# A feed-forward's second product over pairs of token tiles by Strassen's seven products

## The edit

Two token tiles (A1, A2) and the two halves of the contraction make a 2 x 2 matrix of blocks; w2 of the group is cut into 2 x 2 blocks of 128 x 512 likewise. Where before eight block products were computed for a pair (24 matmuls), now seven are (21), with Winograd's sums: DVE makes the four sums of the gated blocks (S1 to S4) and the four of w2 (T1 to T4) in each group, and ACT and DVE split all seven blocks of either side. Products 0, 1 and 2 go into two of the outputs each: DVE adds each of them from PSUM to one residual block, and ACT copies products 0 to 3 to SBUF, from where GpSimd adds them to a second one (`x2[:, 512:D]`). The copies have two buffers. DVE may read a bank of products 0 to 2 only after ACT's copy, and PE takes a bank again after both. Before the first group GpSimd changes the residuals to differences of blocks, and in the last group GpSimd (pairs 0 to 2) and DVE (pair 3) change them back. There is one staging buffer for weights instead of two. The pairs are spread over the group: pair 3 of the group before lies between hidden steps 1 and 2, pair 0 after step 4, pairs 1 and 2 back to back after step 5. The sample tokens keep eight matmuls in a group. The order of the final tiles is another.

```diff
-OUT_TILES = [0, 1, 2, 3, 4, 5, 8, 6, 7]
-FINAL_TILES = [0, 1, 2, 3, 4, 5, 6, 8, 7]
+FINAL_TILES = [3, 0, 4, 1, 5, 2, 8, 7, 6]
+PAIRS = [(0, 3), (1, 4), (2, 5), (6, 7)]
+PRODUCTS = [(A11, B11), (S1, T1), (S3, T3), (S2, T2), (A12, B21), (A22, T4), (S4, B22)]
+ADDED = [(0, 0, 0), (1, 1, 0), (2, 0, 1), (4, 0, 0), (5, 1, 0), (6, 0, 1)]
+PAIR_PE, PAIR_DVE, PAIR_ACT = 7, 6, 4
...
+        y_copy = con[:, 0:1024].rearrange("p (s t) -> p s t", s=2)
...
+            pool.wait_ge(xn_done, tiles_before(N_STAGES))
+            for x1, x2 in pairs:
+                nc.gpsimd.tensor_tensor(x2[:, 0:512], x2[:, 512:D], x2[:, 0:512], ALU.subtract).then_inc(xt_done, 1)
+                nc.gpsimd.tensor_tensor(x1[:, 512:D], x2[:, 512:D], x1[:, 512:D], ALU.subtract).then_inc(xt_done, 1)
+
+            def add_copies(i, p, at, first=False):
+                x = pairs[p][1][:, 512:D]
+                for m in range(4):
+                    pool.wait_ge(y_act, i * Y_ACT + (at + m + 1))
+                    if not (first and m == 0):
+                        pool.wait_ge(y_pool, i * Y_ACT + (at + m))
+                    nc.gpsimd.tensor_tensor(x, y_copy[:, m % 2, :], x, ALU.add).then_inc(y_pool, 1)
...
+            def copies(i, act_at, pe_at, first=False, products=range(4)):
+
+                for j in products:
+                    act.wait_ge(y_pe, i * Y_PE + (pe_at + j + 1))
+                    if not (first and j < 2):
+                        act.wait_ge(y_pool, i * Y_ACT + (act_at + j - 1))
+                    nc.scalar.activation(y_copy[:, j % 2, :], ps[:, bank_of(pe_at, j), :], ACT.Copy).then_inc(y_act, 1)
...
+                copies(i, 0, 0, first)
+                if not last:
+                    split_w1(i)
+                    silu(i, 5)
+                    for p in (1, 2):
+                        copies(i, p * PAIR_ACT, p * PAIR_PE)
+                    split_w3(i)
+                    blocks_hi(i, 5)
...
+            def sums_of(i, cols, count):
+
+                g = [g_all[:, b, cols] for b in range(7)]
+                add(g[S1], g[A21], g[A22], ALU.add, gc_done)
+                dve.wait_ge(gc_done, i * 8 + (count + 1))
+                add(g[S2], g[S1], g[A11], ALU.subtract, gc_done)
+                dve.wait_ge(gc_done, i * 8 + (count + 2))
+                add(g[S4], g[S2], g[A12], ALU.subtract, gc_done)
+                dve.wait_ge(gc_done, i * 8 + (count + 3))
...
+            def add_pair(i, p, pe_at, dve_at, act_at):
+                tiles = [x_res[:, PLACE[t], :] for t in PAIRS[p]]
+                for m, (j, e, q) in enumerate(ADDED):
+                    if m < 3:
+
+                        dve.wait_ge(y_act, i * Y_ACT + (act_at + j + 1))
+                    else:
+                        dve.wait_ge(y_pe, i * Y_PE + (pe_at + j + 1))
+
+                        dve.wait_ge(y_dve, i * Y_DVE + (dve_at + m - 2))
+                    x = tiles[e][:, 512 * q:512 * (q + 1)]
+                    nc.vector.tensor_tensor(x, ps[:, bank_of(pe_at, j), :], x, ALU.add).then_inc(y_dve, 1)
...
+            def second_part(i):
+                w2_sums(i)
+                gate_step(i, 2)
+                w2_lows(i)
+                gate_step(i, 3)
+                gate_step(i, 4)
+                add_pair(i, 0, 0, 0, 0)
+
+            def next_weights(i):
+                lo_of(0, raw0, i * 3 + (F0_UNIT + 4))
+                for p in (1, 2):
+                    add_pair(i, p, p * PAIR_PE, p * PAIR_DVE, p * PAIR_ACT)
+                lo_of(1, raw0, i * 3 + (F0_UNIT + 5))
+                gate_step(i, 5)
...
+            add_pair(end, 3, 3 * PAIR_PE + 2, 3 * PAIR_DVE + 2, 3 * PAIR_ACT)
+            dve.wait_ge(y_pool, GROUPS * Y_ACT)
+            x1, x2 = (x_res[:, PLACE[t], :] for t in PAIRS[3])
+            for n, (x, q) in enumerate(((x2, 0), (x1, 1))):
+                x = x[:, 512 * q:512 * (q + 1)]
+                dve.wait_ge(y_dve, end * Y_DVE + 3 * PAIR_DVE + 2 + 5 + n)
+                nc.vector.tensor_tensor(x, x2[:, 512:1024], x, ALU.subtract).then_inc(post_dve, 1)
+            for n in (3, 4, 5):
+                final_norm(n)
+            fold(2, y_fold)
+            for n in (6, 7):
+                final_norm(n)
...
+            def pair(i, p, pe_at, dve_at, act_at, ahead=None, first=False):
+
+                a = slice(p * P, (p + 1) * P)
+
+                def read(by_dve, by_act, dve_from, act_from):
+                    if by_dve:
+                        pe.wait_ge(y_dve, i * Y_DVE + (dve_from + by_dve))
+                    if by_act:
+                        pe.wait_ge(y_act, i * Y_ACT + (act_from + by_act))
+
+                for j, (s, t) in enumerate(PRODUCTS):
+                    if j >= 4:
+                        read(j - 3, 0, dve_at, act_at)
+                    elif ahead:
+                        read(*((0, 4), (4, 0), (5, 0), (6, 0))[j], *ahead)
...
+                    three(ps[:, bank_of(pe_at, j), :], g_hi[:, s, a], g_lo[:, s, a], w2_hi[:, t, :], w2_lo[:, t, :],
+                          True, True).then_inc(y_pe, 1)
...
             with pe.Fori(1, GROUPS - 1) as i:
-                pe.wait_ge(lo_done, i * 3 + (F0_UNIT + 2))
-                hidden(i, range(6))
-                outputs(i)
+                hidden(i, range(2))
+                rest(i)
+                hidden(i, range(2, 5))
+                first_pair(i)
+                hidden(i, [5])
+                next_pair(i, 1)
+                next_pair(i, 2)
```

More of the change, by code:

```diff
@@ L173, in build @@
         pv = tensor(ctx, "pv", [P, V_ALL])
+        with ExitStack() as later:
+            g_sum = tensor(later, "g_sum", [P, 2, NS], F32R)
         wa2 = tensor(ctx, "wa2", [RANK2, HA * KA])
@@ L176, in build @@
         raw0 = tensor(ctx, "raw0", [P, 2048])
+        with ExitStack() as scratch:
+            w_all = tensor(scratch, "w_all", [P, 2048])
         whi = [tensor(ctx, f"whi{s}", [P, 2048], F32R) for s in range(2)]
@@ L230, in build @@
         ffn = ExitStack()
-        raw1 = tensor(ffn, "raw1", [P, 2048])
         yscope = ExitStack()
+        raw1 = tensor(yscope, "raw1", [P, 2048])
         f_xn3 = tensor(yscope, "f_xn3", [P, 4, D])
         yscope.close()
[L235 to L240, removed]
+        w2_hi = tensor(ffn, "w2_hi", [P, 7, 512], F32R)
+        with ExitStack() as sums:
+            w2_all = tensor(sums, "w2_all", [P, 7, 512])
+        w2_lo = tensor(ffn, "w2_lo", [P, 7, 512], F32R)
+        g_hi = tensor(ffn, "g_hi", [P, 7, 512], F32R)
+        with ExitStack() as sums:
+            g_all = tensor(sums, "g_all", [P, 7, 512])
+        g_lo = tensor(ffn, "g_lo", [P, 7, 512], F32R)
         g_samp = tensor(ffn, "g_samp", [P, 2, 2, NS], F32R)
-        tensor(ffn, "f_gap", [P, 2384])
+        tensor(ffn, "f_gap", [P, 80])
         f_hi = tensor(ffn, "f_hi", [P, KT_D, NTOK], F32R)
@@ L517, in raw_of, with wide, stage_parts, turn_bank @@
             return raw_one if u == 1 else raw0
+        def wide(ap):
+            return ap.rearrange("p (a d) -> p a d", a=2)
+        def stage_parts(n):
+            hole = p_main[:, 0:2, KTL + 2:KTL + 6, :].rearrange("p c a t -> p c (a t)")
+            first = PLACE[4 * (n % 2)]
+            scratch = {0: [wide(val[:, j, :]) for j in range(4)],
+                       1: [wide(val[:, j, :]) for j in range(4)],
+                       2: [wide(f_xn[:, j, :]) for j in range(3)] + [hole],
+                       3: [wide(f_xn3[:, j, :]) for j in range(4)]}[n]
+            main = [(first + j, P, scratch[j] if n == 1 else wide(x_res[:, first + j, :]), scratch[j])
+                    for j in range(4)]
+            s_scratch = {0: wide(val[0:NS, 4, :]), 3: wide(raw1[0:NS, 0:D])}.get(n)
+            samp = (8, NS, wide(x_res[0:NS, 8, :]), s_scratch) if s_scratch is not None else None
+            hi, lo = (h_hi, h_lo) if n < 2 else (f_hi, f_lo)
+            return main, samp, hi, lo, HALF if n == 3 else 0, HALF if n == 0 else SEQ, V_GMIX if n < 2 else V_GFFN
+        N_STAGES = 4
+        def turn_bank(n, k):
+            return [1, (6, 4)[k % 2], (2, 3)[k % 2], 4 + k % 4][n]
+        def tiles_before(n):
+            return sum(len(stage_parts(m)[0]) + bool(stage_parts(m)[1]) for m in range(n))
         @block.gpsimd
@@ L603, in _ @@
                                             p_samp[:, GT:GT + NH, :], ALU.mult).then_inc(s_og, 1)
[L607 to L633, removed]
+            pairs = [[x_res[:, PLACE[t], :] for t in pair] for pair in PAIRS]
+            pool.wait_ge(xn_done, tiles_before(N_STAGES))
+            for x1, x2 in pairs:
+                nc.gpsimd.tensor_tensor(x2[:, 0:512], x2[:, 512:D], x2[:, 0:512], ALU.subtract).then_inc(xt_done, 1)
+                nc.gpsimd.tensor_tensor(x1[:, 512:D], x2[:, 512:D], x1[:, 512:D], ALU.subtract).then_inc(xt_done, 1)
@@ new lines, in add_copies, with change_back @@
+            def add_copies(i, p, at, first=False):
[5 more added lines that the diff above has]
```

(189 more changed lines are left out.)

164 lines of the change are left out of this document (84 added, 80 removed).

## The program it belongs to

```python
D_MODEL = 1024
D_FF = 2816
def swiglu(h, w1, w3, w2):
    return (jax.nn.silu(h @ w1) * (h @ w3)) @ w2
...
    x = x + m
    x = x + swiglu(rmsnorm(x, norm_ffn[l]), w1[l], w3[l], w2[l])
return rmsnorm(x, norm_final), ...
```

## Baseline

| what | value |
|---|---|
| time, median of 3 runs | 1385.36 us (1384.95 to 1385.5) |
| profiled execution: time, span of its trace | 1384.89 us, 1383.1 us |
| PE busy | 1360.7 us (98%) |
| DVE, ACT, GpSimd (POOL) busy | 632.0 (46%), 380.7 (28%), 62.1 us (4%) |
| chain of waits that ended last: PE, DVE, DMA, ACT | 94%, 2%, 1%, 1% |
| granted TensorE clock, mean | 0.997 |
| residual additions on DVE (L1706) | 198, 688 ns each |
| w2 matmuls of prompt tokens (L1753, L1754, L1755 with g_hi or g_lo) | 3 x 352, 512 columns each |

### One profiled run, no edit

One profiled execution on the slowest core, in us unless ns is written; L12 is line 12 of the kernel. 1 busy time (PEld: TensorE's weight loads), 2 busy tenths in 40 slices (PEclk: granted clock), 3 DMA queues, 4 the chain that ended last, 5 costly groups with the idle time before them and its releaser, 6 DMA issues.

```text
span 1383.1 us, 20842 instructions
## 1 busy us (share of the span) xinstructions
PE 1360.7 (98%) x8932; PEld 1243.5 (90%) x8932; DVE 632.0 (46%) x953; ACT 380.7 (28%) x539; POOL 62.1 (4%) x105
## 2 busy tenths in 40 slices
PE   7999999999999999999999999999999999999997
PEld 6997899988878779998999999999999999989896
DVE  4324685663236766555243433334242434252527
ACT  5226355623236555341010101010101010101115
POOL 0010322000003110000000000000000000000000
PEclk9999999999999999999999999999999999999999
DMA  5622101453132022220101010000101010101003
GB/s 185 169 79 89 64 32 64 137 164 110 64 121 94 31 91 75 95 105 31 62 31 61 30 54 25 36 37 32 59 30 61 30 61 30 61 30 61 30 1 129
DMA packets 28471, 95.14 MB, mean 69 GB/s; under 512 B 2272, under 2 KB 15872, under 8 KB 19584
## 3 DMA queue, kind: packets, MB, share of 16 engines
q1 hardware_dynamic: 28416, 94.33, 19.4%
HBM read 86.07 MB, written 8.00 MB: 68 GB/s over the span
## 4 chain that ended last, share of the span: by engine, by line
PE 94%; DVE 2%; DMA 1%; ACT 1%; issue 0%; SPq 0%; DVEq 0%; ACTq 0%
PE ps L1753 28%; PE ps L1755 28%; PE ps L1754 28%; PE ps L1760 1%; PE ps L1761 1%; PE ps L2082 1%; PE ps L2078 1%; PE ps L1965 1%; PE ps L2065 1%; PE ps L1791 1%; PE ps L2055 1%; PE ps L2043 1%; DMA raw<-in_wstream_a 0%; DMA x_res<-in_x_prompt 0%; DVE x_res L1697 0%; PE ps L2027 0%
## 5 line engine op out<-in xcount | busy, mean ns | idle before, releaser
L1753 PE MATMUL ps<-f_hi,whi 128*128 128x384 f32 (+1 forms) x1056 | 347.9, 329 | 0.7 <-DVE f_lo L1206 0.7
L1754 PE MATMUL ps<-f_lo,whi 128*128 128x384 f32 (+1 forms) x1056 | 347.7, 329 | 0.0
L1755 PE MATMUL ps<-f_hi,wlo 128*128 128x384 f32 (+1 forms) x1056 | 347.6, 329 | 0.0
L1675 DVE TENSOR_TENSOR gated<-gated,ps 128x384 f32<-128x384 f32 (+1 forms) x66 | 35.1, 532 | 400.1 <-ACT gated L1092 400.1
L1092 ACT ACTIVATE gated<-ps 128x384 f32<-128x384 f32 (+1 forms) x66 | 31.3, 475 | 664.5 <-PE ps L1755 664.5
L1753 PEld LDWEIGHTS ps<-f_hi,whi 128*128 128x128 f32 x1056 | 198.4, 188 | 1.5 <-DVE f_lo L1206 1.0
L1754 PEld LDWEIGHTS ps<-f_lo,whi 128*128 128x128 f32 x1056 | 198.4, 188 | 0.5
L1755 PEld LDWEIGHTS ps<-f_hi,wlo 128*128 128x128 f32 x1056 | 198.4, 188 | 0.0
L1706 DVE TENSOR_TENSOR x_res<-ps,x_res 128x512 f32<-128x512 f32 x198 | 132.6, 688 | 63.8 <-PE ps L1755 63.8
L1753 PE MATMUL ps<-h_hi,whi 128*128 128x320 f32 (+2 forms) x464 | 155.6, 335 | 0.4 <-DVE h_lo L1206 0.4
L1755 PE MATMUL ps<-h_hi,wlo 128*128 128x320 f32 (+2 forms) x464 | 153.3, 330 | 0.0
(11 more groups left out here) (277 smaller groups left out, 1841.2 us busy)
## 6 DMA issues: line engine op xcount, KB each, us to landing
raw<-in_wstream_f SPq DMA_DIRECT2D x33, 1024.0 KB, 4.8
raw<-in_wstream_a SPq DMA_DIRECT2D x19, 1024.0 KB, 4.8
raw<-in_wstream_b SPq DMA_DIRECT2D x16, 1024.0 KB, 4.8
x_res<-in_x_prompt SPq DMA_DIRECT2D x12, 512.0 KB, 5.0
out_y_prompt<-x_res SPq DMA_DIRECT2D x7, 512.0 KB, 2.6
x_res<-in_state_hgrn SPq DMA_DIRECT2D x4, 512.0 KB, 8.7
val<-in_x_prompt SPq DMA_DIRECT2D x4, 512.0 KB, 8.2
out_new_hgrn_s<-x_res SPq DMA_DIRECT2D x4, 512.0 KB, 5.1
```

Source lines behind the costliest of these rows:

```text
L1675: nc.vector.tensor_tensor(gated[:, s, 0:w], gated[:, s, 0:w], ps[:, 2 * s + 1, 0:w], ALU.mult).then_inc(gm_done, 1)
L1753: nc.tensor.matmul(out, a_hi, b_hi, start=first, stop=False)
L1754: nc.tensor.matmul(out, a_hi, b_lo, start=False, stop=False)
L1755: return nc.tensor.matmul(out, a_lo, b_hi, start=False, stop=last)
```

## A guess before measuring

PE was taken to bound the feed-forward: 1385.4 us less 29.9 for saved matmuls, plus 11 for PE's new waits and 6 for the end, gave 1372 us, range 1359 to 1384.

## On the chip

Change in run time: +1.5%.

The kernel after takes 1406.9 us (median of four executions) against 1385.28 us of the kernel before in the same runs: the ratio is 1.0154, with a 95% interval from 1.0134 to 1.0174. It is 21.6 us slower, where 1372 us had been forecast. One of the four executions took 4645.66 us; the ratio leaves it out. The profiled execution took 1406.72 us, its span is 1404.9 us, and its mean granted TensorE clock is 0.990 (0.997 before).

The account below looks back on a forecast made before the run.

Parts of the forecast that it names:

- the matmuls saved: Product with w2: 21 matmuls instead of 24 a pair, 132 in 11 groups at 0.227 us, 29.9 us removed.
- PE's new waits: In the product with w2, PE waits for PSUM banks behind GpSimd's additions: 1.0 us a group, 11 us in all.
- the end: Behind the last matmul: GpSimd's last additions, two subtractions and several norms queue, about 6 us more than 8.1 us before.
- what bounds the kernel: Feed-forward: PE, busy 98% of the span with 94% of the chain of waits; other engines' work in a group hides.
- The new sums on DVE: In each group, DVE's sums were to fit under the hidden steps.
- The single prices: Product with w2: GpSimd's addition 1.27 us, ACT's copy 0.61 us, DVE's addition 0.68 us.
- lone pair: Product with w2: chain ends near 4.3 us, PE wants product 6's bank at 4.1 us; about 0.2 us lost.
- The two pairs back to back: Pair 2 right behind pair 1: GpSimd's backlog makes the lone pair's 0.2 us loss 0.5 to 1 us.
- The rival: Loop: GpSimd's additions take 1.9 us, PE waits some 5 us a group, near 1418 us; any slower outcome had 0.13.

## Afterwards

### Why the prediction was wrong

**What was said, and what came.** The forecast was 1372 us, 13 us faster. It took 29.9 us off for the matmuls saved, put 11 us back for PE's new waits (1.0 us in each of 11 groups) and 6 us for the end. The kernel took 1406.9 us, 21.6 us slower than before. Term by term, between the two traces:

| term | forecast, us | measured, us |
|---|---|---|
| 132 matmuls saved, 0.227 us each | -29.9 | -30.0 |
| what PE newly loses in the first ten groups, net | +10 | +27.8 |
| the same in the last group, up to PE's last matmul | +1 | +15.2 |
| behind PE's last matmul | +6 | +8.8 |

The measured losses are what is left of the spans once the saved matmuls are taken off, 27.2 us in ten groups and 2.7 in the last. The step that failed is PE's new waits: 11 us were forecast, and 43 us came, the half clock behind two of them included.

**The main cause** is in two parts. In the ten groups of the loop the whole gain went into waits for PSUM banks, which GpSimd's additions hold through the two copy buffers: the product with w2 takes 22.03 us a group where 12 fewer matmuls should have made it 19.1, and a group takes 71.57 us against 71.63. With GpSimd adding only 64 of the 512 columns in the loop (0.32 us an addition, not 1.30; the rest of that sum is left out) a group took 69.19 us and the kernel 1383.78 us. That is 23.1 us off with nothing else changed. Then the last group and what follows it cost 21.3 us more than before, and nothing pays for that: 12.4 us until PE's last matmul and 8.8 us behind it.

**Right: what bounds the kernel, and what a matmul costs.** PE does bound the loop, a matmul of 512 columns did cost 0.227 us, and 12 fewer in a group are 2.72 us. The new sums on DVE did hide under the hidden steps (47.62 us against 48.01). The single prices were also right: 1.30 us for GpSimd's addition (1.27 was said), 0.60 us for ACT's copy, 0.69 us for DVE's addition.

**Wrong in size: PE's waits, 1.0 us a group.** The mechanism was named rightly (product 0, its copy, GpSimd's addition, the copy of product 2 into the freed buffer, DVE's addition, then the bank for product 6). The product with w2 and the sample lost 3.1 us a group against the full pace of 0.227 us a matmul:

- Pair 3 was counted as a lone pair at 0.2 us, and is the largest miss. It lost 1.2 us. ACT, in order, stood at the split of a gated block while the pair's first product lay ready. With the copies put ahead of that split pair 3 took 5.24 us and not 5.97, and the kernel 1398.16 us, 8.7 us less.
- A lone pair's chain was forecast to end 4.3 us after the pair's start, and that was right: in pair 1 of one group PE took the bank for product 6 4.36 us after its first matmul. The lone pair 0 lost 0.39 us all the same, where 0.2 was said: 0.24 at the bank, and 0.11 because the second matmul behind a wait is late too.
- The two pairs back to back lost 1.36 us together, where 0.7 to 1.2 follows from what was said. GpSimd's additions follow each other at 1.44 us and not at 1.27, and four such steps put the first one of pair 2 up to 0.7 us later; that this makes the difference is worked out from the rows and was not tried.

The hidden steps gave back 0.4 us a group, which nobody had counted, and why they did is not shown.

**The terms were not added up.** Three lone pairs at 0.2 us and the 0.5 to 1 us of pair 2 make 1.1 to 1.6 us by the prediction's own words, and it took 1.0. That is at most 7 of the 35 us between forecast and result.

**Missing: PE's own waits in the last group.** The prediction put the end's price behind PE's last matmul alone. Waits are given here from one matmul's start to the next, less the usual 0.23 us. There GpSimd changes pair 0's residuals back from differences between its additions for pairs 0 and 1, which had no slack: PE waited 3.0 us at one product. With this work moved behind the additions of pair 1 that wait was 0.65 us, the trace 3.9 us shorter in these parts, and the kernel took 1401.16 us. In pair 2 PE waited 6.2 us: ACT had put a split and a table load of 1.28 us ahead of the copies and the squares of finished tiles between them, and DVE the norm of the first finished tile ahead of the addition that PE waited for (ACT's copy of product 0 had ended at 1371.59, and DVE began this addition at 1374.49). With the copies and the additions put first the wait was 3.8 us, since the split still stood ahead of them. PE came to its last matmul 2.9 us sooner, but 2.6 us of that came back behind it, and the kernel took 1404.55 us, which the noise does not tell from 1406.9.

**Missing: the clock behind a wait.** Stretches of the last group (window, length, busy us and count of PE, PEld, DVE, ACT and GpSimd, granted clock, DMA share, GB/s):

```profile
1350.00:1353.60 3.60, 3.60 (x16) 2.74 (x16) 1.90 (x3) 1.20 (x2) 3.38 (x4) 1.00 0.02 5
1357.50:1360.80 3.30, 3.30 (x13) 3.16 (x12) 1.25 (x2) 0.05 (x1) 3.08 (x3) 0.50 0.00 0
1361.00:1366.00 5.00, 5.00 (x36) 5.00 (x35) 0.00 (x0) 0.00 (x0) 1.32 (x2) 1.00 0.00 0
...
1375.20:1380.90 5.70, 5.67 (x13) 4.51 (x14) 4.07 (x6) 4.10 (x11) 4.69 (x5) 0.50 0.23 92
```

Behind the wait of 3.0 us and again behind that of 6.2 us the granted clock was 0.50, which is 1.2 GHz, and behind the second matmuls of 512 columns started 0.43 us apart. In the run whose first wait was 0.65 us the clock stayed at 1.00 in the hidden step that followed, and this step took 7.05 us and not 8.33. So the wait of 3.0 us cost 4.3 here. The clock does not always fall: in the run with GpSimd's additions cut to 64 columns the last group has the same wait, and the clock stayed at 1.00 behind it (PE's row, then a stretch as above; the hidden step took 7.04 us):

```profile
1335.62 0.51 PE L1964 MATMUL ps<-w_hi,g_hi 128*128 128x512 f32 x1 [2.86 <-DVE x_res L1873]
...
1336.50:1343.40 6.90, 6.90 (x49) 6.90 (x48) 0.85 (x2) 0.00 (x0) 4.34 (x4) 1.00 0.00 0
```

Of the five traces with this wait the clock fell behind it in four. What decides it is not shown.

**Too small: the tail, 6 us.** It was 8.8 us: 16.8 us and not 8.0 (8.1 had been said). Behind PE's last matmul come GpSimd's last addition (until 1389.5, PE having ended at 1388.0), two subtractions, three norms of earlier tiles (3.67 us), the sample's fold, and only then the squares of the last three tiles on ACT, which had waited 5.54 us. With the fold put ahead of those norms the tail was 1.7 us shorter, and a new wait of 1.51 us for DVE stood in it. That the rest of the 8.8 us is the same queue is read from the trace and was not tried.

**The rival.** The way in which it was to end slower, 1418 us, had GpSimd's additions slowed to 1.9 us by the other engines and PE waiting some 5 us a group. They were not slowed (1.30 us), and PE lost 3.1 us a group in the loop. So 1418 us came nearer to the result than the forecast, but not by its cause.

**What stays open.** More than two copy buffers would tell whether GpSimd's pace or the buffers' number is what counts; the layout of SBUF has a gap of 80 columns where one buffer takes 512, and it was not tried. The changes to the last group and the tail were tried one at a time, and of the 21.3 us that these cost none of them gave back more than some 4.

### What to carry to other kernels

Work saved on the bounding engine is worth what is left when the results can be taken away as fast: add up the hand-over of one bank from engine to engine, with the step from start to start (1.44 us here, not 1.27), and hold it against the time that the bank is needed again. Look for every place where an in-order engine meets the new work behind something that waits for another engine: one split ahead of a copy cost 0.7 us a group here. Read the first and last rounds of a loop separately, for what hides under the next round in the middle (copies, changes back, norms) stands in the open there, and a wait of PE there can cost clock as well.

### What the runs showed of the hardware

- A wait of a bank costs more than itself: the matmul at which PE resumed was followed by the next after 0.33 or 0.34 us and not 0.23 us, at every wait of the loop that the trace shows. In the kernel after, pair 3 of one group:

```profile
1029.11 0.39 PE L1965 MATMUL ps<-w_hi,g_lo 128*128 128x512 f32 x1
1029.70 0.50 PE L1963 MATMUL ps<-w_hi,g_hi 128*128 128x512 f32 x1 [0.20 <-DVE x_res L1872]
1030.04 0.39 PE L1964 MATMUL ps<-w_lo,g_hi 128*128 128x512 f32 x1
...
1030.97 0.39 PE L1965 MATMUL ps<-w_hi,g_lo 128*128 128x512 f32 x1
1031.78 0.50 PE L1963 MATMUL ps<-w_hi,g_hi 128*128 128x512 f32 x1 [0.41 <-DVE x_res L1872]
1032.11 0.39 PE L1964 MATMUL ps<-w_lo,g_hi 128*128 128x512 f32 x1
```

  The first wait shows 0.20 us of idle time, and the starts are 0.59 and 0.34 us apart where 0.23 and 0.23 are usual: 0.47 us lost, over twice what the bracket shows. Part of that difference is the record, which gives a matmul 0.39 us while the next one usually starts after 0.23; the late second matmul is the other part.

- DVE can be held up by GpSimd. The small subtraction on DVE for the sample (128x128, both inputs in SBUF) took 0.28 us in the kernel after, with GpSimd idle, and 1.35 us while GpSimd was adding, in the run that put ACT's copies of pair 2 ahead of the squares. The Trainium skill, page "SBUF — State Buffer", section "Who interferes with whom", says that a DVE instruction with two SBUF inputs contends with a GpSimd instruction that reads SBUF; these two rows agree. So does the loop: DVE's subtraction of 128x2048, both inputs in SBUF, took 2.56 us at 1011.40 where GpSimd's last addition lay over its first 0.40 us, and 2.28 us in the run with additions of 64 columns, where GpSimd was done by then. GpSimd's own additions lost little: 1.30 us, against 1.27 us for a product of the same size in the kernel before; what runs beside them in the loop is mostly DVE's additions, which take one input from PSUM.

- GpSimd's addition of 128x512 took 1.9 times as long as DVE's (1.30 and 0.69 us). The Trainium skill, page "GPSIMD Engine Reference", section "Engine selection", puts GpSimd at about twice as slow for operations of two inputs; this trace agrees.
